# gMLP spatial bias added by VectorE in PSUM from a broadcast f32 tile, in place of eight matmuls with a ones matrix per block

## The diff under test

The eight ones-matrix matmuls of a block go. In their place VectorE adds a broadcast f32 tile of the bias (128 partitions, 4 KB each) to S in PSUM, in place, waits for that, and then multiplies as before. The bias tile comes by one broadcast DMA at the start, 512 KB written, in place of two rows of 4 KB, and VectorE's preparation of the bf16 parts (two casts, three memsets, a subtraction, copies) goes.

```diff
--- before.py
+++ after.py
@@ -35,7 +35,6 @@
         self.psb = self.ps.bitcast(BF16)
         self.off = 0
         self.ident = self.small([128], BF16)
-        self.ones128 = self.small([128], BF16)
         self.neghalf = self.small([2], F32)
         self.cw = [self.small([44, 4], F32) for _ in range(2)]
         self.tails = self.small([22, 2, 2], F32)
@@ -45,7 +44,7 @@
         self.ncb = self.small([16], F32)
         self.stats = {n: self.small([4, 4], F32) for n in ("ain", "av", "aout", "f0", "b", "f1")}
         self.base = (self.off + 63) // 64 * 64
-        assert self.base + 206848 <= SB_BYTES, self.base
+        assert self.base + 208896 <= SB_BYTES, self.base
         self.const_sem = self.sem("const_ready")
         self.s_meaned = self.sem("rows_meaned")
         self.n_meaned = 0
@@ -170,13 +169,10 @@
         self.gf = c.at(194560, [1024], F32)
         self.prod = [c.at(198656 + 2048 * a, [8, 128], BF16) for a in range(2)]
         self.xo = c.at(202752, [1024], BF16)
-        self.bs128 = c.at(204800, [8, 128], BF16)
+        self.bsb = c.at(204800, [8, 128], F32)
         self.wsf = c.at(49152, [8, 128], F32)
         self.wsb = c.at(53248, [8, 128], BF16)
         self.identf = c.at(55296, [128], F32)
-        self.btmp = c.at(57344, [1024], F32)
-        self.bhi = c.at(61440, [1024], BF16)
-        self.blo = c.at(63488, [1024], BF16)
         self.norm = RowNorm(c, "ain")
         self.vnorm = RowNorm(c, "av")
         self.onorm = RowNorm(c, "aout", c.out_norm, 0)
@@ -189,9 +185,8 @@
         self.s_wsb = c.sem("a_wsb")
         self.s_wsT_pe = c.sem("a_wsT_pe")
         self.s_wsT = c.sem("a_wsT")
-        self.s_bz = c.sem("a_bias_zero")
         self.s_b = c.sem("a_bias_in")
-        self.s_bs = c.sem("a_bias_step")
+        self.s_Sb = c.sem("a_S_with_bias")
         self.s_in = c.sems("a_in", 6)
         self.s_hst = c.sems("a_h_stored", 6)
         self.s_xost = c.sem("a_xo_stored")
@@ -310,13 +305,11 @@
         b = c.pe_take_unit(e, ("aS", n), ("prod", self.s_prod), n + 1)
         if n == 0:
             e.wait_ge(self.s_wsT, 3)
-            e.wait_ge(self.s_bs, 6)
         e.wait_ge(self.s_vn, n + 1)
         vn = self.vn[n % 2]
         for g in range(8):
             out = c.ps[:, b * 512 + g * 128: b * 512 + (g + 1) * 128]
-            e.matmul(out, lhsT=vn[:, g * 128:(g + 1) * 128], rhs=self.wsT[:, g, :], start=True, stop=False)
-            ins = e.matmul(out, lhsT=c.ones128, rhs=self.bs128[:, g, :], start=False, stop=True)
+            ins = e.matmul(out, lhsT=vn[:, g * 128:(g + 1) * 128], rhs=self.wsT[:, g, :], start=True, stop=True)
         ins.then_inc(self.s_S, 1)
 
     def pe_O(self, e, n):
@@ -449,22 +442,8 @@
         self.dve_res(e, 2 * i + 1)
 
     def dve_spatial(self, e):
-        c = self.core
         e.wait_ge(self.s_ws, 16)
         e.tensor_copy(out=self.wsb, in_=self.wsf).then_inc(self.s_wsb, 1)
-        e.wait_ge(self.s_b, 32)
-        e.tensor_copy(out=self.bhi[0:64, :], in_=self.btmp[0:64, :]).then_inc(self.s_bs, 1)
-        bsf = self.bs128.rearrange("p a b -> p (a b)")
-        e.memset(bsf, 0.0).then_inc(self.s_bs, 1)
-        e.memset(c.ones128, 0.0).then_inc(self.s_bs, 1)
-        e.wait_ge(self.s_bs, 3)
-        e.tensor_tensor(out=self.blo[0:64, :], in0=self.btmp[0:64, :], in1=self.bhi[0:64, :],
-                        op=ALU.subtract).then_inc(self.s_bs, 1)
-        e.tensor_copy(out=bsf[0:1, :], in_=self.bhi[0:1, :])
-        e.wait_ge(self.s_bs, 4)
-        e.tensor_copy(out=bsf[32:33, :], in_=self.blo[32:33, :]).then_inc(self.s_bs, 1)
-        e.memset(c.ones128[0:1, :], 1.0)
-        e.memset(c.ones128[32:33, :], 1.0).then_inc(self.s_bs, 1)
 
     def dve_wsT(self, e):
         e.wait_ge(self.s_wsT_pe, 1)
@@ -494,8 +473,12 @@
             e.wait_ge(self.s_u, 2 * (i - 2) + 2)
         if n >= 2:
             e.wait_ge(self.s_O, n - 1)
-        e.tensor_tensor(out=self.prod[n % 2], in0=self.core.ps[:, b * 512: b * 512 + 1024].rearrange(
-            "p (a b) -> p a b", a=8, b=128), in1=self.u_sb[:, i % 2, :, s * 128:(s + 1) * 128],
+        if n == 0:
+            e.wait_ge(self.s_b, 16)
+        S = self.core.ps[:, b * 512: b * 512 + 1024].rearrange("p (a b) -> p a b", a=8, b=128)
+        e.tensor_tensor(out=S, in0=S, in1=self.bsb, op=ALU.add).then_inc(self.s_Sb, 1)
+        e.wait_ge(self.s_Sb, n + 1)
+        e.tensor_tensor(out=self.prod[n % 2], in0=S, in1=self.u_sb[:, i % 2, :, s * 128:(s + 1) * 128],
             op=ALU.mult).then_inc(self.s_prod, 1)
 
     def dve_res(self, e, n):
@@ -519,7 +502,6 @@
         e.memset(c.neghalf, -0.5)
         for k in range(8):
             e.dma_start(out=self.Wu[:, k, :], in_=w["a_w_in"][k * 128:(k + 1) * 128, 0:1024]).then_inc(self.core.s_win[k], 16)
-        e.memset(self.btmp, 0.0).then_inc(self.s_bz, 1)
         self.norm.pool_power(e, 0)
         self.norm.pool_power(e, 1)
         for k in range(8):
@@ -575,9 +556,7 @@
             self.sp_load(e, n)
         e.dma_start(out=self.wsf, in_=w["a_w_s"].rearrange("g i j -> i g j")).then_inc(self.s_ws, 16)
         e.dma_start(out=self.gv, in_=w["a_v_norm_g"].partition_broadcast(128)).then_inc(self.s_gv, 16)
-        e.wait_ge(self.s_bz, 1)
-        e.dma_start(out=self.btmp[0:1, :], in_=w["a_b_s"][0:1, :]).then_inc(self.s_b, 16)
-        e.dma_start(out=self.btmp[32:33, :], in_=w["a_b_s"][0:1, :]).then_inc(self.s_b, 16)
+        e.dma_start(out=self.bsb.rearrange("p a b -> p (a b)"), in_=w["a_b_s"][0].partition_broadcast(128)).then_inc(self.s_b, 16)
         self.sp_load(e, 4)
         self.sp_load(e, 5)
         e.dma_start(out=self.gf, in_=w["f_norm_g0"].partition_broadcast(128)).then_inc(c.s_cw, 16)
```

## The computation

```python
def gmlp_mixer(h, w_in, v_norm_g, w_s, b_s, w_out):
    z = jax.nn.gelu(h @ w_in)                  # 1024 -> 2048
    u, v = jnp.split(z, 2, axis=-1)
    v = rmsnorm(v, v_norm_g)
    w = jnp.where(mask[None], w_s, 0)          # (8 groups, 128, 128)
    v = v.reshape(B, S // 128, 128, 8, 128)    # blocks of 128 rows
    s = jnp.einsum('gij,bnjgc->bnigc', w, v) + b_s.T[None, None, :, :, None]
    out = u * s.reshape(B, S, 1024)
    return out @ w_out

h = h + gmlp_mixer(rmsnorm(h, a_norm_g[0]), a_w_in[0], a_v_norm_g[0], a_w_s[0], a_b_s[0], a_w_out[0])
# then h + conv_ffn(...), then chunk_attention and a second conv_ffn, then a final rmsnorm
```

## Baseline

| | us |
|---|---|
| time, median of 3 runs | 3048.71 (3043.64 to 3486.08) |
| the profiled execution: its own time | 3046.73 |
| its span on the slowest core (core 5) | 3045.1 |
| spans of the 8 cores | 3015.5 to 3045.1 |
| TensorE busy (share of the span) | 2869.3 (94%) |
| VectorE busy | 1944.2 (64%) |

### Its profile

The page is one execution under the profiler, slowest core; times in us unless marked ns, Lnnn a source line. Parts: engine busy times, 40 slices in busy tenths (PEclk is TensorE's granted clock), DMA queues, the critical chain, the costliest instruction groups (busy, mean ns, idle before and its releaser), DMA issues.

```text
span 3045.1 us, 51197 instructions; the slowest of 8 cores (3015.5 to 3045.1 us)
## 1 busy us (share of the span) xinstructions
PE 2869.3 (94%) x17864; PEld 1481.9 (49%) x17864; DVE 1944.2 (64%) x3041; ACT 1355.0 (44%) x2440; POOL 710.3 (23%) x899
## 2 busy tenths in 40 slices
PE   5999997988999999999999999989999999999998
PEld 2566653433344444343666666654444444444443
DVE  2555556576695686866455555557596695685875
ACT  2344445233353453434366646665353353453442
POOL 2222234132232332322000000003232232322322
PEclk9999999999999999999999999999999999999999
DMA  8455599596344343043544444444402012012011
GB/s 155 118 133 132 133 156 128 120 112 135 90 77 113 78 92 106 1 166 118 112 112 112 112 112 112 112 153 164 147 8 70 22 49 70 15 56 70 1 56 42
DMA packets 286641, 294.49 MB, mean 97 GB/s; under 512 B 174898, under 2 KB 221234, under 8 KB 284084
## 3 DMA queue, kind: packets, MB, share of 16 engines
q1 hardware_dynamic: 225156, 224.63, 27.3%
q0 software_dynamic: 61232, 66.59, 14.3%
HBM read 197.85 MB, written 126.35 MB: 106 GB/s over the span
## 4 chain that ended last, share of the span: by engine, by line
PE 66%; DVE 16%; issue 10%; DMA 4%; ACT 2%; POOL 1%; SPq 1%; DVEq 0%; ACTq 0%; POOLq 0%
PE ps L716 20%; PE ps L699 15%; DVE big L792 8%; DVE big L798 6%; PE ps L1047 4%; PE ps L1007 4%; PE ps L1022 4%; PE ps L1034 4%; PE ps L330 4%; PE ps L293 3%; PE ps L304 3%; PE ps L1093 2%; PE ps L1070 2%; DVE big L795 1%; DMA big<-f_w_down 1%
## 5 line engine op out<-in xcount | busy, mean ns | idle before, releaser
L699 PE MATMUL ps<-big 128*128 128x512 bf16 x5632 | 1235.0, 380 | 23.1 <-DVE big L798 8.1
L699 PEld LDWEIGHTS ps<-big 128*128 128x128 bf16 x5632 | 547.4, 98 | 706.0 <-issue 61.9
L716 PE MATMUL ps<-big 128*128 128x512 bf16 x2816 | 636.6, 390 | 80.7 <-DVE big L798 36.3
L841 POOL TENSOR_TENSOR big<-big 128x512 bf16<-128x512 f32 x352 | 448.6, 1274 | 827.3 <-ACT big L749 818.8
L795 DVE SCALAR_TENSOR_TENSOR big<-ps,big 128x510 f32<-128x510 f32 x704 | 526.8, 748 | 75.1 <-DVE big L792 2.3
L742 ACT ACTIVATE big<-ps,big 128x512 f32<-128x512 f32 x704 | 529.0, 775 | 42.4 <-PE ps L699 42.1
L792 DVE SCALAR_TENSOR_TENSOR big<-ps,big 128x511 f32<-128x511 f32 x704 | 521.7, 741 | 18.2 <-ACT big L742 11.1
L716 PEld LDWEIGHTS ps<-big 128*128 128x128 bf16 x2816 | 280.7, 100 | 436.1 <-issue 121.9
L132 ACT ACTIVATE big<-big 128x1024 bf16<-128x1024 f32 x192 | 202.6, 1055 | 587.3 <-DVE big L806 269.3
L749 ACT ACTIVATE big<-big 128x512 f32<-128x512 f32 x352 | 221.6, 630 | 468.7 <-DVE big L798 431.2
L140 POOL TENSOR_SCALAR big<-big 128x1 f32<-128x1 f32 x192 | 62.8, 327 | 1470.5 <-ACT big L132 1468.3
(11 more groups left out here) (89 smaller groups left out, 1964.1 us busy)
## 6 DMA issues: line engine op xcount, KB each, us to landing
hmid<-big SPq DMA_DIRECT2D x96, 512.0 KB, 2.7
big<-hmid SPq DMA_DIRECT2D x64, 512.0 KB, 4.1
big<-hin SPq DMA_DIRECT2D x32, 512.0 KB, 5.5
xf<-big SPq DMA_DIRECT2D x64, 256.0 KB, 2.4
big<-hmid SPq DMA_DIRECT2D x16, 1024.0 KB, 6.2
hout<-big SPq DMA_DIRECT2D x32, 512.0 KB, 2.6
big<-f_w_in POOLq DMA_DIRECT2D x22, 512.0 KB, 8.8
win<-f_w_in POOLq DMA_DIRECT2D x22, 512.0 KB, 5.8
```

The lines of the kernel that those rows point to most:

```text
L699: ins = e.matmul(c.bank(b + half), lhsT=W[:, k, c0:c0 + 128], rhs=self.hnT[t % 2][:, k, :], start=(k == 0), stop=(k == 7))
L716: ins = e.matmul(c.bank(u + half), lhsT=self.gated[:, k, b * 128:(b + 1) * 128], rhs=self.Wd[:, k, half * 512:(half + 1) * 512], start=(k ...
L841: e.tensor_tensor(out=self.gated[:, j, :], in0=self.accG[n % 3], in1=self.accU[n % 3], op=ALU.mult).then_inc(self.s_prod, 1)
```

## A guess before measuring

The prediction took TensorE to bound phase A: 13.4 us removed less about 3 us lost at the start gives 10 us, from 3046 to 3048 us before to 3037 us, with 3028 to 3048 in 8 of 10 cases.

## Timing with the edit

The kernel needs nearly the same time, 0.28% less.

| | us |
|---|---|
| before, median of 22 runs | 3046.54 (3036.33 to 3486.08) |
| after, median of 22 runs | 3039.82 (3029.56 to 3473.66) |
| ratio after to before | 0.9972, 95% interval 0.9961 to 0.9983 |
| the profiled execution: its own time | 3040.60 |
| its span on the slowest core (core 3) | 3039.1 |

The change makes the kernel faster by 0.28%, or 8.5 us (3046.54 x 0.0028; 5.2 to 11.9 us by the interval). The ranges reach up to 3486 us because in some executions of either kernel a half of the cores runs at a lower clock; the ratio leaves these out.

A forecast was written before the change was run, and what follows sets the result against it.

The forecast's parts named there:

- TensorE bounds phase A and a matmul of 128 columns costs 0.056 us: Phase A: TensorE always busy, VectorE at 57%; S's 16 matmuls take 0.90 us, and eight removed save 0.45 us a block.
- The additions of the steady tiles are hidden: Steady tiles of phase A: each addition, likened to one of 1.22 us, falls into VectorE slack; TensorE should not wait.
- the way to end slower: Each tile: VectorE's longer turn delays a PSUM unit or operand by over 0.9 us; with the start's loss, 3056 us.
- Thirty blocks gain, two of them among the first ConvFFN steps: 28 steady blocks and two among the first ConvFFN steps lie on TensorE's path: 30 x 0.45 = 13.4 us removed.
- The sum: Whole kernel: 13.4 us removed less about 3 us lost at the start, giving a gain of 10 us.
- The down weights are requested when phase A ends, so they move with it: ConvFFN's first down step: its weights are requested at phase A's end, so the gain should be kept.
- About 3 us of loss at the start: Start: broadcast adds 2.8 us at most, perhaps half; block 1's addition 1.2 us before the first O step; together about 3.

## Review

### Why the prediction was right, and where its terms were off

The main cause of the result: TensorE sets the pace of phase A, and it lost eight matmuls of 0.056 us a block, while the addition that replaced them went into idle time of VectorE. The 14 steady tiles went from 329.5 us to 316.96 us, 12.5 us, the same on all cores, and without any addition they took 316.97 us. What was given back at the two ends left 8.5 us (5.2 to 11.9) in the comparison, and 4.9 us (1.5 to 8.2) when the same kernel was measured a second time. With the ones matmuls taken out and nothing put in, the kernel was 10.9 us faster (6.4 to 15.5).

1. **TensorE bounds phase A and a matmul of 128 columns costs 0.056 us: right.** S fell from 0.90 to 0.45 us a block. The Trainium skill, page "TensorE: Matmul & The Clock Gate", section "Wait — 56ns, not 53.3ns?", gives 128 columns at 2.4 GHz plus about 2.5 ns, 55.8 ns from start to start; the trace agrees, with 0.45 us for eight at a granted clock of 1.00. The recorded length of one such matmul, 0.22 us, would have given four times the saving: what counts is the step from start to start.

2. **The additions of the steady tiles are hidden: right.** An addition with its wait takes 1.33 us, where the prediction took 1.22 from the residual addition. Over 250 us VectorE's busy time rose from 141.01 to 172.99 us, TensorE's stayed at 250.00, and the gap ahead of the residual addition went from 5.54 to 3.20 us. So the way to end slower, in which VectorE's longer turn costs TensorE more than 0.9 us in each tile, did not come about. The Trainium skill, page "VectorE: DVE Perf Modes", section "Why PSUM operands drop a tier", caps an f32 operation with a PSUM operand at the 1× mode; the trace agrees, with 1.23 us for 1024 elements both where the result goes to PSUM and where it goes to SBUF.

3. **Thirty blocks gain, two of them among the first ConvFFN steps: wrong for those two.** The sum had 0.9 us of gain for them. In that stretch TensorE waits for VectorE anyway: with the ones matmuls taken out and nothing put in, its first wait grew from 2.5 to 3.4 us and it came out of the second one no sooner (46.5 us after the first up step, 46.2 before). The additions then make it later. The last gMLP product ends two additions later, GpSimd starts its ConvFFN products only after that one (idle for 11.12 us in place of 8.44 on every core), and a normalisation on VectorE waits for GpSimd, ahead of the taps that TensorE needs. TensorE left its second wait 46.2 to 46.7 us after the first up step in the four kernels without these two additions, 47.6 to 48.9 us in the three with them and 54.3 us with four additions in place of one. So this is not a lack of idle time on VectorE, which stands still for 9 us there; the addition is on a chain through three engines. The prediction had carried the slack of the steady tiles over to this stretch. It costs about 1 to 2.7 us, and no term of the sum stood for it.

4. **"The down weights are requested when phase A ends, so they move with it": wrong, though the weight wait was not what took the gain.** Two of the eleven loads are issued then; GpSimd issues the other nine between its own ConvFFN products, which start late for the reason just given. The last issue came 69.3 us after the first up step before and 72.0 us after the change, so it moved by 8.5 us where the first up step moved by 11.2. TensorE's wait for these weights stayed what it was (5.0 ± 1.6 and 5.6 ± 1.7 us), as TensorE itself was late by about as much. With the additions of the last two blocks taken out the last issue came after 69.3 us, against 70.7 us in a kernel that had them on the same chip. With four in place of one it came after 77.4 us in place of 71.7, the first down step was 5.9 ± 2.4 us later and the whole 7.2 us longer (5.0 to 9.4). That run shows that VectorE's work here reaches the whole almost in full. What the two single additions cost in the whole no run settles: the kernel without them was 4.6 us faster than the one before (1.2 to 8.2), no more than the changed kernel at its second measurement.

5. **About 3 us of loss at the start: too much, by what the steady tiles see.** The first U step of the steady tiles came at 94.3 ± 0.6 us before and 95.6 ± 0.5 after, 1.3 us later. The addition ahead of the first O step is real: from the first S to the first O step it took 11.2 us, and 9.9 us without additions (10.4 before, with the ones matmuls). The broadcast holds up the weights: the last V weights landed at a mean of 59.5 us in the five profiles that load it early, 58.1 at the least, and at 57.2 us in the three without it or with it late, 57.9 at the most. In the first S step it shows less: 70.3 to 73.2 us, mean 71.7, against 70.3 to 70.5, and on the one chip where both kinds ran 70.6 and 70.4. Between 0 and 2 us reach TensorE. Nor does TensorE stand idle for the 33.63 us that the chain shows for the weights. That is the time the load was under way; in the first 60 us of that core its matmuls were busy for 34.38 us, and the 15 us given with the profile before are near its weight loads, 15.92 us:

```profile
0.00:60.00 60.00, 34.38 (x160) 15.92 (x160) 12.58 (x18) 11.05 (x19) 16.41 (x36) 1.00 1.00 186
```

The sum was 10 us for 8.5 measured. By the stages it is the steady gain of 12.5 us, less 1.3 ± 0.8 us ahead of the steady tiles, less 2.7 ± 0.5 us at the end of phase A: 8.5 ± 1.0 us where TensorE leaves its second wait. The prediction had the first, put too much on the second and missed the third. At the end of phase A it was 3.6 us too high (a gain of 0.9 in place of a loss of 2.7) and at the start 1.7 us too low (3 in place of 1.3), and that the second made up for half of the first is luck.

What stays open: the time of the whole is that of the slowest of eight cores. That core is often one which waits 10 us or more for the down weights, while others wait for none. The stages behind the first down step have the same code in all kernels and still measured 2505 to 2512 us by profile. In part this seems to follow from the wait itself: over all eight profiles these stages took 5.1 us longer on the 32 cores that waited over 5 us than on the 19 that did not wait. TensorE's granted clock was lower behind such a wait, in the kernel before on core 5 (13.8 us of waiting) and core 7 (none), 20 us from about the first down step (on core 5 1.75 us ahead of it, on core 7 0.8 us):

```profile
530.00:550.00 20.00, 18.25 (x75) 7.87 (x76) 1.23 (x1) 1.15 (x2) 0.75 (x2) 0.85 0.08 30
```

```profile
515.00:535.00 20.00, 20.00 (x95) 9.01 (x94) 4.95 (x7) 3.29 (x7) 4.75 (x9) 1.00 0.07 27
```

This scatter is as large as the terms looked for. The kernel without additions was 5.8 us faster than the one before (1.5 to 9.7) where its stages promised 12. Part of that gap is the comparison: the stages of the kernel before come from a profile whose eight cores average 3029.8 us, while on the chip of the kernel without additions they average 3025.2 us. Averaged over the cores and not by the slowest, that kernel gained 7.3 ± 1.5 us there, and the one with the ones matmuls out and nothing put in 10.8 ± 0.8. Why these two differ, with steady parts that agree to 0.01 us, is not known; the broadcast is in the first and the preparation of the bias in the second.

### What to carry to other kernels

Moving work from a full engine to one with gaps is worth what the full engine saves, but only in the stage that was looked at. Follow the same instruction through the stages where its last repetitions overlap the next phase: 28 of the 32 additions cost nothing, and the ones at the two ends are on a chain. Idle time of an engine is slack only for work that nothing waits for; VectorE stood still for 9 us in that stretch, and the additions still delayed TensorE. And when an engine issues transfers between its computing steps, ask which engine paces those steps; more work there delays the transfer too (8 us more of additions moved the last issue by 5.7 us).

### What the runs showed of the hardware

The first down step came 28.1 to 30.5 us after the last issue of the down weights in the means of all eight profiles, 29.4 ± 1.5 and 29.5 ± 2.4 us in the two whose last issues lay 5.7 us apart. This is no fixed time of the transfer. On single cores the last of these loads landed 10 to 38 us after its issue, and where it landed early the down step came when TensorE got there, 22 to 25 us after the issue. The DMA engines were busy there, with a share of 0.80 to 1.39 in each 20 us between 440 and 520 us (core 3, before). So the same wait for the same loads was 0 on some cores and 13.8 us on another in one execution. Behind a wait of 13.8 us the granted clock of TensorE was 0.85 over 20 us, with 75 matmuls, and on a core without the wait it was 1.00, with 95 matmuls.
